# Gated-delta mixer over the prompt: chunk loop unrolled, with the next chunk's inverse built between the state steps

**Trace summary.** One profiled execution on the slowest core, in us unless ns is written; L12 is line 12 of the kernel. 1 busy time (PEld: TensorE's weight loads), 2 busy tenths in 40 slices (PEclk: granted clock), 3 DMA queues, 4 the chain that ended last, 5 costly groups with the idle time before them and its releaser, 6 DMA issues. The chain is left out here.

```text
span 2815.7 us, 31305 instructions
## 1 busy us (share of the span) xinstructions
PE 2248.9 (80%) x9850; PEld 1356.4 (48%) x9850; DVE 1215.9 (43%) x2588; ACT 667.6 (24%) x1475; POOL 264.3 (9%) x410
## 2 busy tenths in 40 slices
PE   7999997986777775588845699975999938884688
PEld 3454565545676764356622344631654416661333
DVE  1000002675656553499821011064989946630111
ACT  2121001221222220366610011042012116640011
POOL 0000000002323220000013100031000000002300
PEclk9999999997887875699966799997999969986689
DMA  6001111100000002200029800111200120006841
GB/s 231 31 33 45 60 31 33 33 0 15 4 7 4 4 8 60 67 19 16 8 67 306 299 30 23 38 40 63 85 11 34 45 94 24 23 3 206 271 151 42
DMA packets 133268, 180.34 MB, mean 64 GB/s; under 512 B 23104, under 2 KB 103392, under 8 KB 132112
## 3 DMA queue, kind: packets, MB, share of 16 engines
q1 hardware_dynamic: 98648, 130.30, 13.9%
q10 hardware_dynamic: 24640, 25.41, 2.8%
q0 software_dynamic: 9856, 23.13, 2.5%
HBM read 152.48 MB, written 30.70 MB: 65 GB/s over the span
## 5 line engine op out<-in xcount | busy, mean ns | idle before, releaser
L538 PE MATMUL banks<-actT 128*128 128x350 f32 (+1 forms) x960 | 285.4, 461 | 12.3 <-ACTq L548 12.3
L198 PE MATMUL banks<-fr_w,actT 128*128 128x512 f32 (+1 forms) x640 | 238.9, 531 | 0.0
L538 PEld LDWEIGHTS banks<-actT 128*128 128x128 f32 x960 | 183.7, 192 | 113.1 <-ACTq L548 12.5
L474 PE MATMUL banks<-ptg_w,heads 128*128 128x512 f32 (+1 forms) x432 | 185.8, 592 | 1.7 <-ACT heads L426 1.7
L2726 DVE TENSOR_SCALAR_CACHE_REDUCE ch_hits<-c_chosen,ch_cand 128x384 bf16<-128x384 f32 (+1 forms) x186 | 175.8, 945 | 18.0 <-DVE ch_cand L2731 12.2
L198 PEld LDWEIGHTS banks<-fr_w,actT 128*128 128x128 f32 x640 | 113.8, 193 | 126.0 <-issue 126.0
L2170 PE MATMUL banks<-a_pages,actT 128*128 128x512 f32 x384 | 166.3, 593 | 0.0
L474 PEld LDWEIGHTS banks<-ptg_w,heads 128*128 128x128 f32 (+1 forms) x432 | 77.7, 180 | 109.3 <-issue 109.3
L600 PE MATMUL banks<-actT,aq_w 128*128 128x350 f32 (+1 forms) x384 | 120.1, 473 | 12.6 <-DMA aq_w<-w_in_e_dram 12.6
L1546 ACT ACTIVATE aa_prob<-aa_prob,aa_mx 128x128 f32<-128x128 f32 (+7 forms) x128 | 98.1, 767 | 74.0 <-DVE aa_mx L1647 73.7
L2170 PEld LDWEIGHTS banks<-a_pages,actT 128*128 128x128 f32 x384 | 72.3, 190 | 88.9 <-issue 88.9
(11 more groups left out here) (505 smaller groups left out, 3644.3 us busy)
## 6 DMA issues: line engine op xcount, KB each, us to landing
tok_rows<-fr_stage SPq DMA_DIRECT2D x8, 1028.0 KB, 3.9
fr_w<-w_in_e_dram SPq DMA_DIRECT2D x8, 1024.0 KB, 21.1
actT<-w_in_e_dram SPq DMA_DIRECT2D x6, 1024.0 KB, 5.3
a_pages<-cache_a_k_dram SPq DMA_DIRECT2D x48, 128.0 KB, 4.3
a_pages<-cache_a_v_dram SPq DMA_DIRECT2D x48, 128.0 KB, 4.0
a_pages<-w_out_e_dram SPq DMA_DIRECT2D x3, 2048.0 KB, 12.6
ptg_w<-w_in_o_dram SPq DMA_DIRECT2D x3, 2048.0 KB, 12.8
c_pages<-cache_c_k_dram SPq DMA_DIRECT2D x48, 128.0 KB, 3.9
```

Of the source, the lines that this page charges most:

```text
L198: last = nc.tensor.matmul(m.ps[:, j, 0:g[1]], m.actT[:, c, t * P:t * P + P], weights[j][:, c, :], start=(c == 0), stop=(c == KC - 1))
L474: last = nc.tensor.matmul(m.ps[0:r, j, 0:g[1]], rows[:, slot, c, 0:r], weights[j][:, c, :], start=(c == 0), stop=(c == KC - 1))
L538: last = nc.tensor.matmul(m.ps[:, NS * j + k, 0:tn], wring[:, s, c, j * P:(j + 1) * P], m.actT[:, c, t0:t0 + tn], start=(c == 0), stop=(c ...
```

**Starting point.**

| | us |
|---|---|
| median of 3 runs (lowest to highest) | 2816.69 (2816.53 to 2825.95) |
| the profiled execution, its span | 2817.39, 2815.7 |
| TensorE busy in the span | 2248.9 (80%) |
| VectorE, ScalarE, GpSimd busy | 1215.9 (43%), 667.6 (24%), 264.3 (9%) |
| mixer: GpSimd's first instruction there, start of the last output copy | 638.1, 1054.7 |
| 638 to 1065: TensorE, VectorE, ScalarE, GpSimd busy | 312.19, 244.13, 96.96, 118.35 |
| granted TensorE clock in 638 to 1065 | 0.79 |

**Reference program.**

```python
def _gdn_chunk(s0, q, k, v, g, beta):
    ...
    gcum = jnp.cumsum(g, axis=-1)
    diff = gcum[..., :, None] - gcum[..., None, :]
    decay = jnp.where(incl, jnp.exp(jnp.where(incl, diff, 0.0)), 0.0)
    kk = jnp.einsum('bhid,bhjd->bhij', k, k)
    a = jnp.where(strict, beta[..., :, None] * decay * kk, 0.0) + jnp.eye(c, dtype=q.dtype)
    rhs = beta[..., None] * (v - jnp.exp(gcum)[..., None] * jnp.einsum('bhid,bhde->bhie', k, s0))
    u = lax.linalg.triangular_solve(a, rhs, left_side=True, lower=True, unit_diagonal=True)
    qk = jnp.einsum('bhid,bhjd->bhij', q, k) * decay
    o = jnp.exp(gcum)[..., None] * jnp.einsum('bhid,bhde->bhie', q, s0) + jnp.einsum('bhij,bhje->bhie', qk, u)
    g_last = gcum[..., -1:]
    s_new = jnp.exp(g_last)[..., None] * s0 + jnp.einsum('bhid,bhie->bhde', k * jnp.exp(g_last - gcum)[..., None], u)
    return s_new, o
```

**Change tried.** The loop is written out, so that each engine's list can hold steps of two chunks. Sums, their exponentials and beta x exp(sum) are made once for all chunks. T_ is applied to beta x v (Vb) and to beta x exp(sum) x k (Kw) of its own chunk, which gives `pre`; the state step then takes u = pre[0] - pre[1]^T state. The state step, output and norm of chunk c-1 stand between the steps of chunk c's inverse, for four heads at a time; distances, decays and triangles of chunk c+1 stand behind the first lift of chunk c. The key and value scalings move from VectorE to ScalarE, q/k/v are read from `mixT` and not staged, and the last lift updates only the half of T_ that is used. PSUM banks 6 and 7 serve the state step, three banks each group.

```diff
-                over_chunks(pe, chunk)
+                def on_state(c, C):
+                    for g in both:
+                        pe.wait_ge(s[g]["pre_out"], c + 1)
+                    pe.wait_ge(z["state_out"], c + 1)
...
+                def lift(c, C, j):
...
+                    for g in both:
+                        pe.wait_ge(s[g]["lt_out"], lifts[c] + j + 1)
+                        if j < len(spans(C)) - 1:
+                            product(g, Y, 0, M(T_, g, 1, C, C), M(U, g, 0, C, C), C, C)
+                        product(g, Y, 1, M(U, g, 0, C, C), M(T_, g, 1, C, C), C, C).then_inc(s[g]["lift_mm"], 1)
+                def prepare(c, C):
+                    for g in both:
...
+                        product(g, X, 0, M(T_, g, 1, C, C), M(Vb, g, 0, C, P), C, P)
+                        product(g, X, 1, M(Kw, g, 0, C, P), M(T_, g, 1, C, C), P, C).then_inc(s[g]["pre_mm"], 1)
...
+                def chunk(c, C):                       # TensorE
+                    scores(c, C)
+                    if c:
+                        on_state(c - 1, P)
+                    transposed(c, C)
+                    square(c, C)
+                    if c:
+                        within(c - 1, P)
+                    quad(c, C)
+                    if c:
+                        to_state(c - 1, P)
+                    inverse8(c, C)
                     for j in range(len(spans(C))):
+                        lift(c, C, j)
+                        if j == 0:
+                            if c + 1 < NT:
+                                rows(*CHUNKS[c + 1][::2])
+                            if c:
+                                turn_out(c - 1, P)
+                    prepare(c, C)
...
+                def rows_of(c, C):                     # ScalarE
+                    for g in both:
+                        act.wait_ge(s[g]["turn_mm"], c + 1)
+                        for h in range(HG):
+                            nc.scalar.activation(KL[0:C, g, c % 2, h], ps(g, Z, 0, 1, C, P)[:, 0, h], ACT.Copy,
+                                                 scale=one(ex, LEFT, c, C, g, h))
+                            nc.scalar.activation(Kw[0:C, g, 0, h], ps(g, Z, 0, 1, C, P)[:, 0, h], ACT.Copy,
+                                                 scale=one(ex, KEYS, c, C, g, h))
+                            at = 4 + HG * g + h
+                            last = nc.scalar.activation(Vb[0:C, g, 0, h], ps(g, Z, 1, 2, C, P)[:, 0, h], ACT.Copy,
+                                                        scale=m.gates[0:C, c, at:at + 1])
+                        last.then_inc(s[g]["kl_out"], 1)
...
+                def chunk(c, C):
+                    rows_of(c, C)
+                    if c:
+                        of_state(c - 1, P)
+                    plain(c, C, "nt_mm", lambda g: mat(N, g, 1, 2, C, C), lambda g: ps(g, X, 1, 2, C, C), "nt_out")
+                    plain(c, C, "sq_mm", lambda g: mat(N2, g, 0, 2, C, C), lambda g: ps(g, X, 0, 2, C, C), "sq_out")
+                    plain(c, C, "quad_mm", lambda g: mat(N4, g, 0, 1, C, C), lambda g: ps(g, Z, 0, 1, C, C), "quad_out")
+                    if c:
+                        squares(c - 1, P)
                     for j in range(len(spans(C))):
+                        lift_copy(c, C, j)
+                        if j == 0:
+                            if c + 1 < NT:
+                                decays(*CHUNKS[c + 1][::2])
+                            if c:
+                                to_features(c - 1, P)
...
+                def chunk(c, C):                       # VectorE
+                    triangles(c, C)
+                    if c:
+                        solved(c - 1, P)
+                    diagonal(c, C)
+                    if c:
+                        outputs(c - 1, P)
+                    powers(c, C)
+                    if c:
+                        states(c - 1, P)
+                    inverse8(c, C)
+                    if c:
+                        gated(c - 1, P)
                     for j in range(len(spans(C))):
+                        lift(c, C, j)
+                        if j == 0:
+                            if c + 1 < NT:
+                                distances(*CHUNKS[c + 1][::2])
+                            if c:
+                                normed(c - 1, P)
+                def drain():
+                    for step in (solved, outputs, states, gated, normed):
+                        step(FULL, TAIL)
```

More of the change, by code:

```diff
@@ L824, in delta_prompt @@
     HG = B_H // 2
+    CHUNKS = [(c, c * P, P if c < FULL else TAIL) for c in range(NT)]
     with ExitStack() as own:
@@ L858, in over_chunks @@
[L858 to L864, removed]
+        wide = lambda bank, r, c: m.ps[:, bank, :].rearrange("p (h c) -> p h c", h=B_H)[0:r, :, 0:c]
+        mat = lambda t, g, k0, k1, r, c: t[0:r, g, k0:k1, :, 0:c]
+        feat = lambda c, kind, g, h: m.mixT[:, kind * B_H + HG * g + h, CHUNKS[c][1]:CHUNKS[c][1] + CHUNKS[c][2]]
@@ L877, in same, with loop @@
             return ap[:, 0].rearrange("p (o h) c -> p o h c", o=1).to_broadcast([C, n, HG, C])
+        pair = lambda t, kind, c, C, g: t[0:C, kind, c, HG * g:HG * g + HG]
+        one = lambda t, kind, c, C, g, h: t[0:C, kind, c, HG * g + h:HG * g + h + 1]
+        beta = lambda c, C, g: m.gates[0:C, c, 4 + HG * g:4 + HG * g + HG]
+        def loop(first, chunk, drain):
+            first()
+            for c, _, C in CHUNKS:
+                chunk(c, C)
+            drain()
         with nc.Block() as block:
@@ L881, in _ @@
             def _(sp):
[L882 removed]
+                sp.dma_start(masks[:], io["c_delta_masks"]).then_inc(z["masks_in"], 16)
                 with nc.allow_non_contiguous_dma(reason="a gain vector onto partitions"):
[L884 to L896, removed]
+                    sp.dma_start(norm_g[:], io["norm_b"].rearrange("o p -> p o")).then_inc(z["masks_in"], 16)
+                for c, t0, C in CHUNKS:
+                    if c:
+                        sp.wait_ge(z["gated"], c)
+                        sp.wait_ge(z["gate_in"], 16 * c)
+                    sp.dma_start(gate[0:C, :], m.tok[t0:t0 + C, TOK_R:TOK_R + 512]).then_inc(z["gate_in"], 16)
@@ L905, in gates, with spread @@
[L905 to L909, removed]
-                    for g in both:
[L911 to L918, removed]
+                def spread(c, C):
+                    for g in both:
+                        if c:
+                            pool.wait_ge(s[g]["rows_mm"], c)
+                        nc.gpsimd.tensor_tensor(mat(gu, g, 0, 1, C, C), mask(C, UPPER),
+                                                column(m.gates[0:C, c, HG * g:HG * g + HG], C, C), ALU.mult)\
+                            .then_inc(s[g]["gu_ready"], 1)
@@ L944, in _, with roots, first @@
-                over_chunks(pool, chunk)
+                def roots(c, C):
+                    pool.wait_ge(z["oss_out"], c + 1)
+                    nc.gpsimd.tensor_scalar(ors[0:C], oss[0:C], 1.0 / P, EPS, ALU.mult, ALU.add)\
+                        .then_inc(z["ors_out"], 1)
+                    pool.wait_ge(z["ors_out"], 2 * c + 1)
+                    nc.gpsimd.tensor_tensor(ors[0:C], ors[0:C], minus_half[0:C], ALU.pow).then_inc(z["ors_out"], 1)
+                def first():
+                    nc.gpsimd.memset(minus_half[:], -0.5).then_inc(z["half_set"], 1)
+                    pool.wait_ge(z["half_set"], 1)
+                    pool.wait_ge(z["masks_in"], 32)
+                    spread(0, P)
+                    triangles(0, P)
@@ L946, in _ @@
+                def chunk(c, C):
+                    if c + 1 < NT:
+                        spread(*CHUNKS[c + 1][::2])
+                    blocks_between(c, C)
+                    if c:
+                        roots(c - 1, P)
+                    if c + 1 < NT:
+                        triangles(*CHUNKS[c + 1][::2])
+                loop(first, chunk, lambda: roots(FULL, TAIL))
             @block.scalar
             def _(act):
-                for g in both:
-                    act.sem_inc(s[g]["y_turned"], 1)
@@ L951, in chunk @@
[L951 to L958, removed]
+                copy = nc.scalar.copy
@@ L991, in _, with of_state @@
-                over_chunks(act, chunk)
+                        act.wait_ge(s[g]["lt_mm"], lifts[c] + j + 1)
+                        copy(mat(U, g, 0, 1, C, C), ps(g, Z, 0, 1, C, C)).then_inc(s[g]["lt_out"], 1)
+                def of_state(c, C):
+                    act.wait_ge(z["qs_mm"], c + 1)
+                    if c:
+                        act.wait_ge(z["gated"], c)
+                    for h in range(B_H):
+                        last = nc.scalar.activation(o[0:C, h], wide(QS_BANK, C, P)[:, h], ACT.Copy,
+                                                    scale=one(ex, CUM, c, C, h // HG, h % HG))
+                    last.then_inc(z["qs_out"], 1)
@@ L993, in _ @@
+                def drain():
+                    of_state(FULL, TAIL)
```

(119 more changed lines are left out.)

352 lines of the change are left out of this document (161 added, 191 removed).

**Predicted.** Waits between TensorE, VectorE and ScalarE, not a full engine, bound the mixer; a chunk falls from 47.8 to 41 us: 7 x 6.8 + 10 - 13 = 45 us saved, so 2772 us, range 2748 to 2797 us.

**Effect.** Faster: a run takes 3.0% less time than it did.

| | before | after |
|---|---|---|
| median of 4 runs, us | 2817.25 | 2733.56 |
| lowest to highest, us | 2816.53 to 2825.95 | 2725.92 to 2739.75 |
| mixer in the profiled execution, GpSimd's first instruction to start of the last output copy, us | 645.4 to 1054.7: 409.3 | 644.4 to 969.8: 325.4 |

The ratio is 0.9695, 95% interval 0.9671 to 0.9719. The medians differ by 83.7 us, and in the profiled executions the mixer is 83.9 us shorter. These two executions as a whole differ by 77.6 us: behind the mixer, where the change does nothing, the one after took 1768.3 us and the one before 1761.0 us; in the profiles of the experiments the same part took 1763.9 to 1767.9 us.

A forecast was written before the change was run, and what follows sets the result against it.

The forecast's parts named there:

- The long stretch: Last lift to next chunk's diagonal, about 20.7 us: state step, norm, output leave, sums, distances, decays come earlier; 12.5 us go.
- The first stretch: Before the first lift: state products and four state updates stand between the powers, adding about 1.5 us.
- The pause after the first lift: After the first lift TensorE does next rows, then waits for four distance steps of 0.39 us and norm: about 4.5 us.
- The halved last lift: In the lifts: the last one drops half its work, giving 0.6 us back.
- The ends: First chunk-to-chunk step saves about 10 us; short last chunk, with seventh state step and a drain, loses about 13 us.
- The strongest other way: Pause after first lift brings lower clock to other three lifts: chunk about 50 us, kernel 2836 us; slower given 0.03.

**Why the prediction was wrong on the size, and right on the way.**

The forecast was 2772 us, with a range down to 2748 us; the kernel took 2733.6 us, 84 us less than before and not 45.

**The main cause** is that the state step, norm and output of a chunk no longer stand between its inverse and the next chunk's; the next inverse is built around them. Put back in series, with all else kept, the kernel took 2790.4 us instead of 2733.6: 57 us of the 84. (In series means that the state chain of a chunk stands behind its own inverse on every engine.) With the next chunk's distances and decays late instead of early, the same move is worth 31 us (2782.3 us in series, 2751.1 us between the steps). It is 57 us (2725.8 us) when GpSimd's block masks, the parts of N that the lifts use, are also held until VectorE has masked its diagonals; why that matters is told below. The trace has the gain in one stretch: from the last lift to the next masked diagonal 18.4 us with the chain alone put back in series, 7.3 us after.

A chunk goes from one masked diagonal of VectorE to the next, in three stretches. The means over six of the eight full chunks, without the first and the last of them, beside the forecast:

| stretch of a chunk, us | before | forecast | after | chain alone in series | chain in series, decays late |
|---|---|---|---|---|---|
| masked diagonal to first lift | 13.1 | 14.5 | 13.0 | 11.2 | 11.7 |
| lifts | 14.1 | 18.0 | 16.1 | 14.8 | 13.2 |
| last lift to next diagonal | 20.65 | 8.15 | 7.3 | 18.4 | 17.7 |
| chunk | 47.8 | 40.7 | 36.4 | 44.4 | 42.6 |

Of the 39 us that the forecast missed, about 28 lie in these six chunks, 4.6 us each: 1.9 us in the lifts, 1.5 us in the first stretch, 0.85 us in the wait and 0.3 us of rounding (41 for 40.7). The other 11 us lie at the ends.

- **The long stretch: right.** 12.5 us were to go from the wait before the next diagonal, 13.3 went. One reason given for it was worth little: making the next chunk's distances and decays early. With the chain between the steps it takes 2.15 us off the wait (9.46 to 7.31) and adds 1.3 us to the lifts. In series it takes nothing off: the wait is 18.4 us with them early and 17.7 us with them late, and the kernel without them early took 8 us less (2782.3 against 2790.4). In the late order they run beside the scores, and the products of GpSimd that are made of them beside ScalarE's row scalings, which the chain needs anyway.
- **The first stretch: the step that failed first.** The forecast laid 1.5 us of inserted state work on the time that the stretch had before (13.0 us; its own 13.5 us start at GpSimd's block masks, 0.44 us earlier). The inserted work was about right: 13.0 us on average against 11.2 us with the chain alone in series. The time before was not a floor: 1.8 us of it came from the block masks starting 0.44 us ahead of VectorE's masked diagonal. A diagonal, an operation of VectorE with two operands in SBUF, the on-chip memory, takes 0.69 us alone; beside a mask it took up to 2.85 us. The change makes the diagonal start 0.04 us ahead, and TensorE's first products with it, the squares of the two groups, come 0.75 and 3.50 us after its start instead of 2.50 and 5.26 us. The rest of the stretch does not explain it: from the second square to the first lift it takes 7.8 us before and 7.7 us with the chain alone in series, at granted clocks of 0.70 and 0.71. The row with 5.21 us for two diagonals showed it, beside 1.40 us for the same shape one step later, and the forecast read past it. In the kernel before, holding the masks behind both diagonals took only 0.9 us off the stretch, since the masks then stood beside the next two steps. That the change turned the order round was luck; nothing in the forecast asked for it.
- **The pause after the first lift: mis-sized.** The sum had 4.5 us for rows, four distance steps, norm and turned output. Against the run with both in series the lifts grew by 2.9 us (13.2 to 16.1), 1.6 us of it from the early decays alone. The rows ran under VectorE's second subtraction, and the four distance steps took 1.41 us and not 4 x 0.39. The halved last lift and the other parts gave 0.9 us back and not 0.6.
- **The ends: mis-sized.** The first step from chunk to chunk gained 13.8 us (47.98 to 34.2) and not 10; the start of the mixer up to the first diagonal became 4.1 us shorter (17.2 to 13.1), which the sum left out; the last chunk with its drain cost 8.4 us more (16.0 to 24.4) and not 13. Against that, the step into the short last chunk had been 41.3 us before, and not the 47.8 us that the sum took; it gained 5.7 us.
- **The parts that the forecast did not price.** With state chain and decays both in series the kernel still took 2782.3 us, 35 us less than before. Of a chunk's 5.2 us, 1.4 us come from the first stretch and the order of mask and diagonal, 0.9 us from the lifts (half of the last one is left out), 2.9 us from the wait (sums once, no staging copies, other work on ScalarE; these were not parted). From before to after by these runs: 35 us of these parts, 8 us lost again by the early decays in series, 57 us of the state chain.
- **The strongest other way did not come.** It had the lifts fall to the lower clock and a kernel of 2836 us. The granted clock of the lifts is 1.00 after, as before. The clock told in the first stretch instead: 11.6 us in the chunk at 1.00, 13.5 to 14.0 us in the chunks at about 0.75. What raising it would be worth to a kernel stays open. The kernel before with extra products in TensorE's waits took 2816.3 us, ratio 0.9995, though the clock of its first stretch rose from 0.62 to 1.00 and the part from the second square to the first lift fell from 7.8 to 6.3 us; these products also delayed the transposes by some 2.5 us, and the wait ahead lost what the stretch had gained.

The early distances and decays seemed to be worth 17.6 us, since the changed kernel without them took 2751.1 us. That was the order of mask and diagonal again: without them the masks start first and the first stretch is 15.1 us on average; with the masks held behind the diagonals it is 11.0 us and the kernel 2725.8 us. That is not slower than the changed kernel (ratios to before 0.9663 and 0.9695, with intervals that overlap). Holding the masks in the changed kernel itself was not tried.

**What to carry to other kernels.**

When a chain from one chunk to the next holds work that the next chunk's own long preparation does not need, put that work between the steps of the preparation: here, with TensorE busy for 73% of the mixer in the kernel before and VectorE for 57%, it cost about 3 us a chunk where it was inserted (first stretch 11.2 to 13.0 us, lifts 14.8 to 16.1) and saved 11 us where it had stood (18.4 to 7.3). Before adding costs to a stretch, ask why its rows last as long as they do; an operation that takes over three times as long as its twin one line later (2.45 and 2.84 us against 0.69 us) can be a wait in disguise, and any change of order may lift it or move it. To tell two parts of a change apart, undo each alone and both together, and look in the trace for what else moved: one run by itself put 17.6 us on the wrong part.

**What the runs showed of the hardware that was not expected.**

- VectorE and GpSimd wait for each other in whole instructions. A masked diagonal of 128x512 with two operands in SBUF took 0.69 us when it started ahead of a mask of 128x1024 and up to 2.85 us beside one; the mask took 2.34 us at the least and 2.8 us when it came behind an operation of VectorE. In the kernel before the mask began at 758.03 and the first square that needs the diagonal at 760.97, 2.94 us later, about one mask and one diagonal. An operation with one operand in PSUM (`banks`) did not wait: with the masks held back and the decays late it took 0.68 us at 833.86, inside a mask of 833.36 to 836.16. The Trainium skill, page "SBUF — State Buffer", section "Who interferes with whom", has it so: "Issue order, not op shape, decides who blocks." The trace agrees for two operations that both read SBUF: a mask 0.44 us ahead made the diagonal 2.45 us long, and a diagonal 0.04 us ahead took 0.69 us.
- Holding the masks back does not take that wait away, it moves it: in the kernel before each of the two steps behind the diagonal went to 3.45 us for its two operations (the first of them had 1.40 us), and the kernel took 9.5 us less. In the kernel with the state chain between the steps and late decays the same edit was worth 25.4 us.
- The same instructions met different granted clocks from chunk to chunk. In the kernel after, first stretches at 1.00 (2.4 GHz throughout) and at 0.75 (partly 1.2 GHz) took 11.56 and 13.84 us; ahead of both TensorE had waited about 1.8 us for the first diagonal. All chunks of the kernel before had 0.61 or 0.62 in that stretch, after waits of TensorE of 3.6, 1.2 and 1.7 us.
